# Gated recurrence: the order of VectorE's picking of a head's levels and the next head's second product

### What is the reference?

```python
def hgrn2_mixer(h, w_in, lower_bound, out_norm, w_out, first_layer):
    q, f, i, g = jnp.split(h @ w_in, ...)
    q = jax.nn.silu(q)
    log_f = jax.nn.log_sigmoid(f32)
    k = -jnp.expm1(log_f)
    def step(state, inp):
        q_, k_, v_, g_ = inp
        G = jnp.cumsum(g_, axis=2)
        o_inter = jnp.einsum('bhtk,bhkv->bhtv', q_ * jnp.exp(G), state)
        diff = G[:, :, :, None, :] - G[:, :, None, :, :]
        decay = jnp.where(causal, jnp.exp(jnp.where(causal, diff, 0.0)), 0.0)
        attn = jnp.einsum('bhtk,bhsk,bhtsk->bhts', q_, k_, decay)
        o_intra = jnp.einsum('bhts,bhsv->bhtv', attn, v_)
        ...
    o = rms_norm_2(o, out_norm) * jax.nn.silu(g)
    return o @ w_out
```

### Which lines change?

VectorE's list for one round h was: first product of head h+1, second product of head h+1, pick of head h. It becomes: first product, pick, second product. No instruction is added or taken away, and the lists of the other engines and all waits stay.

```diff
             for h in range(HH):
                 if h + 1 < HH:
                     q_part(2 * h + 2)
-                    q_part(2 * h + 3)
                 else:
                     turn_low(1, 0)
                     turn_low(1, 1)
                 pick(h)
+                if h + 1 < HH:
+                    q_part(2 * h + 3)
                 if h == 0:
                     gates_low(2)
                     gates_low(3)
```

### What does the profiler show before the change?

The page is one execution under the profiler, slowest core; times in us unless marked ns, Lnnn a source line. Parts: engine busy times, 40 slices in busy tenths (PEclk is TensorE's granted clock), DMA queues, the critical chain, the costliest instruction groups (busy, mean ns, idle before and its releaser), DMA issues.

```text
span 997.7 us, 14897 instructions
## 1 busy us (share of the span) xinstructions
PE 977.8 (98%) x5482; PEld 800.0 (80%) x5482; DVE 733.2 (73%) x1086; ACT 521.7 (52%) x733; POOL 129.7 (13%) x163
## 2 busy tenths in 40 slices
PE   8999999999999999999999999999999999999998
PEld 6777788888887888887878888878877778888886
DVE  5787777787678979887878686999768876545454
ACT  6637375445455585873454344456277544434341
POOL 1000100000001000762400000014913120000000
PEclk9999999999999999999999999999999999999999
DMA  9991669799736979006799989658240328555541
GB/s 344 369 354 57 209 259 372 265 368 383 267 113 219 367 264 369 8 32 203 240 381 336 330 297 330 231 183 262 86 170 3 128 86 273 191 188 181 197 158 53
DMA packets 113796, 227.66 MB, mean 228 GB/s; under 512 B 5041, under 2 KB 58561, under 8 KB 113745
## 3 DMA queue, kind: packets, MB, share of 16 engines
q1 hardware_dynamic: 112192, 222.34, 62.2%
q0 software_dynamic: 1408, 4.54, 1.6%
q10 hardware_dynamic: 144, 0.10, 0.1%
HBM read 225.90 MB, written 1.06 MB: 227 GB/s over the span
## 4 chain that ended last, share of the span: by engine, by line
PE 79%; DVE 8%; DMA 5%; ACT 3%; issue 2%; SPq 1%; POOL 1%; DVEq 0%; ACTq 0%; POOLq 0%
PE psum L1980 74%; DMA adaw<-in_ada_w 2%; DVE wlo L1298 1%; DMA raw<-in_attn_w_qkv 1%; DMA raw<-in_ffn_w_in 1%; PE psum L2630 1%; DVE adaw L1319 1%; PE psum L2495 1%; PE psum L1998 1%; DVE arena L1418 1%; DMA raw<-in_attn_w_o 1%; ACT whi L791 1%; DVE res L1427 1%; PE psum L2358 1%; SPq L432 1%
## 5 line engine op out<-in xcount | busy, mean ns | idle before, releaser
L1298 DVE TENSOR_TENSOR wlo<-raw,whi 128x2048 fp32r<-128x2048 f32 (+1 forms) x156 | 310.3, 2005 | 137.4 <-ACT whi L791 137.1
L1980 PE MATMUL psum<-whi,xhi 128*128 128x512 f32 x888 | 350.7, 397 | 5.2 <-DVE xlo L1382 2.1
L1980 PE MATMUL psum<-whi,xlo 128*128 128x512 f32 x888 | 344.9, 390 | 0.0
L791 ACT CAST whi<-raw 128x2048 fp32r<-128x2048 f32 (+1 forms) x157 | 262.6, 1683 | 157.4 <-PE psum L1980 102.1
L1980 PE MATMUL psum<-wlo,xhi 128*128 128x512 f32 x888 | 343.4, 390 | 0.0
L1980 PEld LDWEIGHTS psum<-whi,xhi 128*128 128x128 f32 x888 | 166.7, 188 | 44.3 <-issue 6.5
L1980 PEld LDWEIGHTS psum<-whi,xlo 128*128 128x128 f32 x888 | 166.7, 188 | 35.5
L1980 PEld LDWEIGHTS psum<-wlo,xhi 128*128 128x128 f32 x888 | 166.9, 188 | 32.7
L1319 DVE SCALAR_TENSOR_TENSOR adaw<-adaw,crow 128x1024 f32<-128x1024 f32 x112 | 131.9, 1222 | 3.2 <-DMA adaw<-in_ada_w 3.0
L1980 PE MATMUL psum<-whi,hhi 128*128 128x512 f32 x296 | 115.4, 390 | 0.0
L1980 PE MATMUL psum<-whi,hlo 128*128 128x512 f32 x296 | 115.2, 389 | 0.0
(11 more groups left out here) (284 smaller groups left out, 987.4 us busy)
## 6 DMA issues: line engine op xcount, KB each, us to landing
adaw<-in_ada_w SPq DMA_DIRECT2D x48, 1024.0 KB, 6.9
raw<-in_ffn_w_in SPq DMA_DIRECT2D x88, 512.0 KB
raw<-in_ffn_w_out SPq DMA_DIRECT2D x44, 512.0 KB
raw<-in_w_up SPq DMA_DIRECT2D x16, 1024.0 KB
raw<-in_w_down SPq DMA_DIRECT2D x16, 1024.0 KB
raw<-in_hgrn_w_in SPq DMA_DIRECT2D x16, 1024.0 KB
raw<-in_attn_w_qkv SPq DMA_DIRECT2D x10, 1024.0 KB
adaw<-in_kv_ada_w SPq DMA_DIRECT2D x8, 1024.0 KB, 9.4
```

The source lines that it names most:

```text
L791: sc.copy(whi[:, s, 0:width], raw[:, s, 0:width]).then_inc(hi_ready[s], 1)
L1298: ve.tensor_tensor(wlo[:, s, 0:width], raw[:, s, 0:width], whi[:, s, 0:width].bitcast(F32), ALU.subtract).then_inc(lo_ready[s], 1)
L1980: return te.matmul(dst, lhsT, rhs, start=start, stop=stop, skip_group_check=open_)
```

### How long did it take before?

| what | value |
|---|---|
| time, median of 3 runs | 999.04 us (997.88 to 999.96) |
| profiled execution, its own time | 999.59 us |
| its span | 997.7 us |
| PE, DVE, ACT, POOL busy | 98%, 73%, 52%, 13% |
| granted TensorE clock | 0.999 of full speed |
| chain that ended last, by engine | PE 79%, DVE 8%, DMA 5%, ACT 3% |
| chain between 411.43 and 420.95 us | PE alone |

### What did the forecast say?

TensorE was taken to bound the head loop, paced by transposes waiting for the second product. Longer rounds (3.3 us) and round 1's shift (1.84) made 5.1 us, round 7 added 0.2: 1004.3 us, range 1002.2 to 1006.2.

### Faster or slower?

New time over old: 1.0067, so slower.

The kernel became slower: 1005.51 us median (1004.93 to 1007.01, 4 runs) against 999.08 us of the kernel before in 4 runs, a ratio of 1.0067 (95% interval 1.005 to 1.0085), or 6.43 us. In later series the kernel before took 998.36 us (13 runs) and 998.65 us (14 runs), so the loss is 6.4 to 7.2 us, by the series one compares with.

What follows compares the result with a forecast made beforehand.

Steps and rivals of the forecast that it cites:

- The mechanism: Head loop: transposes wait for the second product, now behind the pick, closing a loop of 6.22 us a round, before 5.56.
- The shift of the transposes in the first round: Round 1 of the head loop: transposes start at 406.90 instead of 405.06, 1.84 us later.
- The length of a round: Head loop, transposes to transposes: 6.22 us against 5.56 before; five rounds take 31.1 us, 3.3 more.
- the pick, brought forward, would not repay this: Head loop: pick comes 1.22 us earlier for the next scores, but transposes issued ahead of them wait for the second product.
- little would be given back behind the loop: Stages behind the head loop: TensorE is 98% busy there, so little of the loss should be recovered.
- the strongest way to be wrong: Behind the loop: waits for weight loads swallow the 5 us, time 999 us; chance of within 0.2% 0.07.
- The sum: Whole head loop: 3.3 us from five rounds and 1.84 from round 1, together 5.1, plus 0.2 for round 7.
- The last round: Round 7 of the head loop: its second scores now wait for the second product, adding an estimated 0.2 us.

### Why was the prediction right, and where its sum was short?

The mechanism held. The forecast was that VectorE's second product for the next head, placed behind the pick of the present head, would hold back TensorE's transposes, which overwrite the PSUM bank that the product reads, and so lengthen nearly every round. The main cause of the 6.43 us is that loop, from the transposes through scores, ScalarE's copies, pick and second product to the next transposes: TensorE waited 5.5 us in six places at the transposes for the second product, where it had not waited at all, and from round 2 on a round took 6.26 or 6.27 us, where from round 1 to round 6 it had taken 5.2 to 6.2, on average 5.56. It is shown by moving the transposes behind the round's first scores, with every wait in place: the loop then adds up to 5.65 us, the rounds took 5.65, and the kernel 1000.46 us, 1.8 above the kernel before. With the same move and the old order the kernel took 1002.74 us, so that the new order was then the better one.

Point by point:

- The shift of the transposes in the first round, forecast at 1.84 us, measured 1.87.
- The length of a round, forecast at 6.22 us from 3.02 between the transposes and the end of the copies, 1.74 for the pick, 1.22 for the second product and 0.10 and 0.14 for the hand-overs, measured 6.26 or 6.27: the second product took 1.25 us and each term was off by at most 0.03.
- That the pick, brought forward, would not repay this: right. The wait of 0.9 us that the scores of round 1 had had for it went, but the transposes stand ahead of these scores in TensorE's list, and they came later than the pick.
- That little would be given back behind the loop: right. The part behind it took 557.58 us, against 557.24 before, and the outcome named as the strongest way to be wrong, 999 us because waits for weight loads would swallow the loss, did not come.
- The sum, forecast at 5.3 us, measured 6.43 in the medians and 6.92 in the loop of the two traces. Two terms were too small. The last round was given 0.2 us and took 0.44 (8.05 against 7.61 to the end of the loop). And one term was missing: from round 1 to round 2 the changed kernel took 7.33 us in its profiled execution, 1.06 more than its other rounds, because TensorE's clock was granted at half, 0.50, for some 3 us behind the first wait, of 1.71 us. With five rounds 0.05 longer, 0.25, these make 5.3 + 0.03 + 0.25 + 0.24 + 1.06 = 6.9 us, the loop of that execution.

The fall of the clock is an addition and not the cause. With the new order in the first round alone the same wait of 1.71 us came, the clock stayed at 1.00 in the profiled execution, and the kernel lost 1.2 us; with the new order in all rounds but that one it lost 5.0, with the clock at 1.00 through the whole loop. Of the four runs of the changed kernel, the two with a mean granted clock of 0.998 took 1005.66 and 1007.01 us, the two with 1.000 took 1005.36 and 1004.93. Only one of the four has a trace, so where the clock fell in another is not shown, and how often it falls, four runs can't tell.

### What carries over to other kernels?

On an engine with time to spare, the order still decides which of its results comes last; before one is moved back, look up who waits for it, releases of a buffer included, and where that waiter stands in its own engine's list. Add up the loop that the new order closes, from an event of one round to the same event of the next, and compare it with the round as it is: here five terms gave 6.22 us for a measured 6.27, while the busy shares did not change. A loop can set the pace without a wait on the list: in the rounds of 5.65 us no wait was listed at the transposes, and only the sum of the loop showed what held them. Where an order costs, moving the waiter can turn its sign: with the transposes behind the first scores the order that lost 6.4 us was 2.3 us better than the other, though neither beat the kernel before.

### What did the runs show of the hardware?

In the kernel before, VectorE's multiply of 128 x 1024 floats took 1.21 to 1.22 us with one input in PSUM, beside GpSimd's multiplies. With q copied to SBUF, so that both inputs lay there, it took 1.2 to 2.9 us, GpSimd's multiply of 128 x 128 went from 0.45 to 0.50 us to as much as 1.45, and the kernel lost 11 us for a copy that was meant to take load off. The Trainium skill, "SBUF — State Buffer", section "SBUF: two separate sides", says that VectorE and GpSimd share one pair of ports, locked for a whole instruction, and that a VectorE operation takes it where it has two SBUF inputs and GpSimd's reads SBUF too. The trace with the copy and the old order agrees: one of VectorE's multiplies began at 410.14 us and ended at 412.99, 1.08 after GpSimd's large one (409.45 to 411.91) had ended, near the 1.2 that it takes by itself, and GpSimd's small one, begun at 411.88, ended at 413.32.

TensorE's clock fell to half behind a wait of 1.71 us in one execution and stayed up behind the same wait, with nearly the same work ahead of it (1.96 of 2.00 us busy against 1.88 of 1.90), in an execution with the new order in the first round alone. The Trainium skill, "TensorE: Matmul & The Clock Gate", section "What's actually happening", has the clock set by how busy the engine has lately been, with two levels, 1.2 and 2.4 GHz; the granted 0.50 and 1.00 agree with the levels, and the two executions show that the same gap need not have the same effect.
